# A 16x16 block inversion with its diagonal blocks gathered on VectorE instead of TensorE, and its broadcast rows read from PSUM

## What was changed

Gather, selection and copies.

- `blocks_by_lane` and `lane_pick` go. In `key_products`, VectorE multiplies each half of the scaled matrix in PSUM by the block mask into `tt` and then reduces it over the blocks into `diag16`. ScalarE's copy of the gathered blocks goes.
- `pick16`, the zeroing of part of `diag16` and the start of `inv16` move into `picks` on VectorE, after `taps(7, 8)`; GpSimd made `pick16` before.
- `inv16` lies in SBUF instead of bank 7.
- The six groups of broadcast rows come in another order and use bank 7 too. Two of them (`spA`, `spB`) are copied to SBUF by ScalarE; `eliminate` reads the other four from PSUM. The copies stand ahead of `activated(12)`.
- Nine elimination steps instead of seven stand ahead of `taps(15)`; the use of `hq` stands between steps 8 and 9; `in_blocks(1)` comes after `taps(16)`, and a copy of the small chunk's block goes.

```diff
-SPREAD = {"sp0": (0, 9), "sp1": (1, 8), "sp2": (2, 7), "sp3": (3, 6), "sp4": (4, 5), "sp5": (10, 11, 12, 13, 14)}
+SPREAD = {"spA": (4, 5), "spB": (10, 11, 12, 13, 14), "sp1": (1, 8), "sp3": (3, 6), "sp0": (0, 9), "sp2": (2, 7)}
...
+        inv16 = at("inv16", [P, 3 * HN, BLOCK], area_r)
-        inv16 = banks[7][:, 0:3 * HN * BLOCK].rearrange("p (a i) -> p a i", i=BLOCK)
...
-                  ("kk1", (4, 5)), ("toks_b", (7,)), ("kk2", (6, 7)), ("kk0", (5,)), ("cd", (4,)), ("inv", (7,)),
-                  ("sp0", (4,)), ("sp1", (6,)), ("sp2", (5,)), ("sp3", (4,)), ("sp4", (6,)), ("sp5", (5,)), ("hq", (5,)), ("fI1", (4, 5)), ("fI2", (6, 7)),
+                  ("kk1", (4, 5)), ("toks_b", (7,)), ("kk2", (6, 7)), ("kk0", (5,)), ("spA", (4,)), ("spB", (6,)),
+                  ("sp1", (5,)), ("sp3", (7,)), ("sp0", (4,)), ("sp2", (6,)), ("hq", (5,)), ("fI1", (4, 5)), ("fI2", (6, 7)),
...
# GpSimd
-            remainders(a_in_ahead, a_in_ahead + SLOTS)
-            pool.wait_ge(masks_filled, 1)
-            pool.tensor_tensor(pick16[:], lower16[:].unsqueeze(1).broadcast_to([P, BLOCK - 1, P]),
-                               eye16[:, 0:BLOCK - 1].unsqueeze(2).broadcast_to([P, BLOCK - 1, P]), ALU.mult) \
-                .then_inc(spread_ready, 1)
-            remainders(a_in_ahead + SLOTS, UNITS)
+            remainders(a_in_ahead, UNITS)
...
# TensorE
-            def blocks_by_lane():
-                claim("cd")
-                for c in (1, 2):
-                    pe.wait_ge(mt_ready, 2 * c)
-                    for half in range(2):
-                        for g in range(P // 32):
-                            own, col = slice(32 * g, 32 * g + 32), 32 * g + BLOCK * half
-                            dst = banks[4][own, P * (c - 1):P * c].rearrange("p (h i) -> p h i", i=BLOCK)
-                            ins = mm(dst, lane_pick[own, half], cb[c]["mt"][own, :, col:col + BLOCK], start=(half == 0), stop=(half == 1))
-                ins.then_inc(stage_done, 1)
             def spread_rows():
-                pe.wait_ge(spread_ready, 2)
+                pe.wait_ge(spread_ready, 4)
                 read_out("kk0")
-                read_out("cd")
...
             a_in(12, 13)
-            blocks_by_lane()
             a_in(13, 14)
             spread_rows()
             a_in(14, 17)
             pe.wait_ge(ksq_ready, 2 * HN)
             head_rows("hq", ksq, 0, N2, N2)
             a_in(17, 19)
+            pe.wait_ge(uu_ready, 1)
+            flip("fI1", 1, "uu")
             pe.wait_ge(uu_ready, 2)
-            flip("fI1", 1, "uu")
-            pe.wait_ge(uu_ready, 3)
             flip("fI2", 2, "uu")
...
# ScalarE
             activated(11)
             squared(11)
-            act.wait_ge(stage_done, DONE["cd"])
-            fn(diag16[:, 0:2 * HN], banks[4][:, 0:2 * P].rearrange("p (a i) -> p a i", i=BLOCK), ACT.Copy).then_inc(taken[4], 1)
             tap3(13)
             rounded(13)
+            for i, name in enumerate(("spA", "spB")):
+                act.wait_ge(stage_done, DONE[name])
+                b, n = BANKS[name][0], (504, 360)[i]
+                fn(spread[:, i, 0:n], banks[b][:, 0:n], ACT.Copy).then_inc(taken[b], 1)
             activated(12)
             squared(12)
-            for i, name in enumerate(SPREAD):
-                act.wait_ge(stage_done, DONE[name])
-                b, n = BANKS[name][0], 504 if i < 5 else 360
-                fn(spread[i][:, 0:n], banks[b][:, 0:n], ACT.Copy).then_inc(taken[b], 1)
             tap3(14)
...
# VectorE, key_products
-                    ins.then_inc(mt_scaled, 1)
-            def identities():
+                    link(ins)
+                    by_block = B["tt"][:, heads].rearrange("p h (b i) -> p h b i", i=BLOCK)
+                    own = block_of[:].unsqueeze(1).unsqueeze(3).broadcast_to([P, n, P // BLOCK, BLOCK])
+                    v.tensor_tensor(by_block, src.rearrange("p h (b i) -> p h b i", i=BLOCK), own, ALU.mult) \
+                        .then_inc(mt_scaled, 1)
+                if c:
+                    dve.wait_ge(mt_scaled, 2 * c)
+                    v.tensor_reduce(diag16[:, HN * (c - 1):HN * c], B["tt"][:].rearrange("p h (b i) -> p h i b", i=BLOCK),
+                                    AX.X, ALU.add).then_inc(spread_ready, 1)
+            def picks():
+                dve.wait_ge(masks_filled, 1)
+                v.tensor_tensor(pick16[:], lanes(lower16[:], BLOCK - 1),
+                                eye16[:, 0:BLOCK - 1].unsqueeze(2).broadcast_to([P, BLOCK - 1, P]), ALU.mult) \
+                    .then_inc(spread_ready, 1)
                 v.memset(diag16[:, 2 * HN:], 0.0).then_inc(spread_ready, 1)
-                dve.wait_ge(taken[7], TURN["inv", 7])
-                link(v.tensor_copy(inv16, lanes(eye16[:], 3 * HN)))
+                link(v.tensor_copy(inv16[:], lanes(eye16[:], 3 * HN)))
...
# VectorE, eliminate: a step reads spread (SBUF) for spA and spB, else the bank
+                    if kept is None:
+                        dve.wait_ge(stage_done, DONE[name])
+                        src = banks[b]
+                    else:
+                        dve.wait_ge(taken[b], TURN[name, b] + 1)
+                        src = spread[:, kept]
...
# VectorE, order
             taps(7, 8)
+            picks()
...
             key_products(1, 1)
             key_products(2, 2)
             taps(10)
-            identities()
             key_products(0, 3)
             taps(11, 12, 13)
             eliminate(0, 3)
             taps(14)
-            eliminate(3, 7)
+            eliminate(3, 9)
             taps(15)
-            eliminate(7, BLOCK - 1)
-            v.tensor_copy(cb[0]["uu"][0:CN0], inv16[0:CN0, 2 * HN:]).then_inc(uu_ready, 1)
-            in_blocks(1)
             dve.wait_ge(stage_done, DONE["hq"])
             v.tensor_scalar(tok[:, 9], banks[5][0:HN, 0:N2], 1e-6, P * 1e-6, ALU.add, ALU.mult).then_inc(taken[5], 1)
+            eliminate(9, BLOCK - 1)
             taps(16)
+            in_blocks(1)
             in_blocks(2)
-            dve.wait_ge(uu_ready, 3)
-            dve.sem_inc(taken[7], 1)
             taps(17, 18)
             flipped("fI1", 1, "tt")
             flipped("fI2", 2, "tt")
```

More of the change, by code:

```diff
@@ L131, in bass_two_blocks @@
         block_of = sb("block_of", [P, P // BLOCK])
-        lane_pick = sb("lane_pick", [P, 2, 2 * BLOCK])
         lower16 = sb("lower16", [P, P])
@@ L243, in bass_two_blocks @@
         N01 = CN0 + P
-        cb = [dict(uu=at("uu0", [P, HN, CN0], area_r + 1024), dd=at("dd0", [P, HN, CN0], area_r + 1536),
+        inv16 = at("inv16", [P, 3 * HN, BLOCK], area_r)
+        cb = [dict(uu=inv16[:, 2 * HN:], dd=at("dd0", [P, HN, CN0], area_r + 1536),
                    kdc=at("kdc0", [P, HN, P], area_x), vb=at("vb0", [P, HN, P], area_x + 4096))]
@@ L258, in bass_two_blocks @@
         pick16 = at("pick16", [P, BLOCK - 1, P], area_a + 17536)
-        spread = [at(f"spread{i}", [P, 512], area_x + 2048 * i if i < 4 else area_a + 25216 + 2048 * (i - 4)) for i in range(6)]
+        spread = at("spread", [P, 2, 512], area_x)
         diag16 = at("diag16", [P, 3 * HN, BLOCK], arena + 41984)
@@ L469, in bass_two_blocks @@
         BANKS = dict(STAGES)
-        DONE = {name: i + 1 for i, name in enumerate(n for n, _ in STAGES if n != "inv")}
+        DONE = {name: i + 1 for i, (name, _) in enumerate(STAGES)}
         TURN = {}
@@ L1398, in new_values @@
                 if c == 0:
-                    pe.wait_ge(uu_ready, 1)
+                    pe.wait_ge(uu_ready, 2)
                 else:
@@ L2561, in _ @@
             v.tensor_reduce(eye16[:], ident[:].rearrange("p (b i) -> p i b", i=BLOCK), AX.X, ALU.add)
[L2562 to L2565, removed]
             v.tensor_reduce(block_of[:], ident[:].rearrange("p (b i) -> p b i", i=BLOCK), AX.X, ALU.add)
@@ L3085, in eliminate @@
                     n, (name, o_) = BLOCK - 1 - k, SPREAD_AT[k]
[L3086 to L3089, removed]
+                    b, kept = BANKS[name][0], ("spA", "spB").index(name) if name in ("spA", "spB") else None
+                    if kept is None:
[4 more added lines that the diff above has]
+                        src = spread[:, kept]
+                    link(v.tensor_tensor(term16[:, :, 0:n], src[:, o_:o_ + 3 * HN * n].rearrange("p (a n) -> p a n", n=n),
+                                         inv16[:, :, k:k + 1].broadcast_to([P, 3 * HN, n]), ALU.mult))
+                    if kept is None and k == SPREAD[name][-1]:
+                        dve.sem_inc(taken[b], 1)
                     link(v.tensor_tensor(inv16[:, :, k + 1:], inv16[:, :, k + 1:], term16[:, :, 0:n], ALU.add))
```

## What the kernel has to compute

```python
qkv, z, b_raw, a_raw = split(h @ w_in)                  # the linear "a_in", 32 tiles of 128 columns
qkv = silu(causal_dwconv(qkv, conv_w))                  # four taps over positions
q, k, v = heads(qkv); q = l2norm(q) * 128 ** -0.5; k = l2norm(k)
...
m = where(strict, einsum("bhnid,bhnjd->bhnij", k_beta, k) * decay, 0.0)
a_mat = eye(CHUNK) + m
u = triangular_solve(a_mat, v_beta, left_side=True, lower=True)
w = triangular_solve(a_mat, k_beta * exp(g)[..., None], left_side=True, lower=True)
...                                                     # scan over the chunks with u and w
```

## Where the time went without the edit

| | us |
|---|---|
| median of 3 runs | 1282.75 |
| lowest, highest | 1281.55, 1282.98 |
| the profiled execution's own time | 1282.98 |
| its span in the profile | 1281.2 |
| TensorE busy | 1257.2 (98%) |
| VectorE busy | 719.1 (56%) |
| ScalarE busy | 711.4 (56%) |
| GpSimd busy | 882.1 (69%) |

### One profiled run, no edit

How to read it: one execution, slowest core, us unless ns; L and a number is a source line. 1 busy time by engine, 2 the same in 40 slices (tenths; PEclk the granted TensorE clock), 3 DMA queues, 4 the chain that set the end, 5 groups by cost and what they waited for, 6 DMA issues and landing times.

```text
span 1281.2 us, 26319 instructions
## 1 busy us (share of the span) xinstructions
PE 1257.2 (98%) x9155; PEld 1166.8 (91%) x9155; DVE 719.1 (56%) x1661; ACT 711.4 (56%) x1283; POOL 882.1 (69%) x387
## 2 busy tenths in 40 slices
PE   9999999999999999999899999999999999999997
PEld 3688899999988898898799999999999999999986
DVE  3989861142487773275763246555633766555633
ACT  3656644554666665476532347666755556666743
POOL 0457957578869888964432227888788887888795
PEclk9999999999999999999998989999999999999999
DMA  9985255356646655733322115555566555555562
GB/s 371 401 338 197 83 199 166 123 154 189 187 132 206 190 174 179 212 107 110 99 82 67 50 49 173 180 176 181 154 185 192 175 182 156 191 181 179 158 194 76
DMA packets 66020, 217.71 MB, mean 170 GB/s; under 512 B 9896, under 2 KB 17320, under 8 KB 62608
## 3 DMA queue, kind: packets, MB, share of 16 engines
q1 hardware_dynamic: 65936, 216.56, 52.9%
HBM read 215.48 MB, written 1.05 MB: 169 GB/s over the span
## 4 chain that ended last, share of the span: by engine, by line
issue 37%; POOL 37%; PE 22%; ACT 1%; POOLq 1%; DVE 1%; DMA 1%; ACTq 0%; DVEq 0%; SPq 0%
POOL w_lo L644 36%; PE bank L757 10%; PE bank L1090 5%; PE bank L849 3%; PE bank L858 1%; PE bank L853 1%; POOL w_lo L651 1%; DMA w_raw<-in_s 1%; ACT w_hi L1619 0%; POOLq L641 0%; PE bank L695 0%; PE bank L700 0%; ACT h L1619 0%; PE bank L696 0%; POOLq L643 0%
## 5 line engine op out<-in xcount | busy, mean ns | idle before, releaser
L644 POOL TENSOR_TENSOR w_lo<-w_raw,w_hi 128x1024 fp32r<-128x1024 f32 x340 | 814.5, 2407 | 361.4 <-ACT w_hi L1619 360.4
L1619 ACT ACTIVATE w_hi<-w_raw 128x1024 fp32r<-128x1024 f32 (+1 forms) x372 | 378.1, 1020 | 125.5 <-PE bank L858 40.9
L757 PE MATMUL bank<-a_hi,w_hi 128*128 128x264 f32 (+3 forms) x704 | 200.5, 285 | 0.1
L757 PE MATMUL bank<-a_hi,w_lo 128*128 128x264 f32 (+3 forms) x704 | 200.2, 284 | 0.0
L757 PE MATMUL bank<-a_lo,w_hi 128*128 128x264 f32 (+3 forms) x704 | 199.9, 284 | 0.0
L734 PE MATMUL bank<-a_parts,w_hi 128*128 128x256 f32 x960 | 173.8, 284 | 0.2
L734 PEld LDWEIGHTS bank<-a_parts,w_hi 128*128 128x128 f32 x960 | 149.7, 192 | 1.0 <-ACTq L1876 0.5
L734 PE MATMUL bank<-a_parts,w_lo 128*128 128x256 f32 x480 | 135.8, 283 | 0.0
L757 PEld LDWEIGHTS bank<-a_hi,w_hi 128*128 128x128 f32 x704 | 132.8, 189 | 0.4 <-DVE a_lo L3500 0.3
L757 PEld LDWEIGHTS bank<-a_lo,w_hi 128*128 128x128 f32 x704 | 132.9, 189 | 0.1
L757 PEld LDWEIGHTS bank<-a_hi,w_lo 128*128 128x128 f32 x704 | 132.9, 189 | 0.0
(11 more groups left out here) (521 smaller groups left out, 2793.4 us busy)
## 6 DMA issues: line engine op xcount, KB each, us to landing
w_raw<-in_s SPq DMA_DIRECT2D x284, 512.0 KB, 3.6
w_raw<-in_down SPq DMA_DIRECT2D x48, 512.0 KB, 3.5
adaw<-in_w_ada SPq DMA_DIRECT2D x16, 1024.0 KB, 10.4
w_raw<-in_down SPq DMA_DIRECT2D x24, 384.0 KB, 3.1
adab<-in_w_ada_first SPq DMA_DIRECT2D x8, 1024.0 KB, 8.9
ctxt<-in_ctx SPq DMA_DIRECT2D x1, 1024.0 KB, 11.3
x<-in_x SPq DMA_DIRECT2D x1, 1024.0 KB, 15.2
out_h<-h SPq DMA_DIRECT2D x4, 256.0 KB, 2.6
```

Of the source, the lines that this page charges most:

```text
L644: pool.tensor_tensor(w_lo[:, s], w_raw[:, s], w_hi[:, s].bitcast(F32), ALU.subtract) \
L757: ins = mm(banks[bank][:, tk], w_[:, s, k], x_[:, k, tk], start=(m == 0), stop=(m == 3 * KD - 1))
L1619: return nc.scalar.activation(out_, in_, f, **kw)
```

## A guess before measuring

The prediction took TensorE to bound this stretch, stopping only where the inversion's chain is late. Delays to broadcasts, hq and kq1, net of small matmuls removed, summed to 4 to 5 us: 1287.0 us, range 1283.3 to 1290.0.

## Timing with the edit

The kernel now needs 1.3% more time.

The changed kernel took 1297.92 us (median of 4 runs, 1296.90 to 1298.95) against 1282.87 us before: a ratio of 1.0131, 95% interval 1.0113 to 1.0148. It is slower by 15 us by the medians and by about 17 us by the ratio, and the time lies above the predicted range.

The account below looks back on a forecast made before the run.

Parts of the forecast that it names:

- the waits of TensorE ahead of the broadcasts, of hq and of what follows: TensorE's waits for the inversion's chain: 0.51 us before the row broadcasts, 2.31 before hq, 0.58 before kq1; their growth decides.
- its sum: Net slowdown expected from later broadcasts, hq and kq1 on TensorE: 4 to 5 us, with nothing behind giving it back.
- end 1.3 us late: Row broadcasts begin near 611.3 us, but their last two groups need banks ScalarE empties near 617, ending about 1.3 us later.
- The reductions: Two VectorE reductions in the gather behind the key products, priced by the 1208 ns row at 2.4 us together.
- the 611.3 us of the prediction: Time in the span near which TensorE's row broadcasts were still expected to begin.
- Two more steps ahead of the taps that feed hq: Two more elimination steps before taps(15), behind the delayed taps(10); hq was put at 631, 2.6 us later.
- VectorE standing still while hq ran: VectorE waits for hq, 3.83 us long, with six steps left; kq1 starts near 645 instead of 640.75.
- The other side: Short multiplies and reductions leave the three waits unchanged; 1.07 us of small matmuls and part of 0.51 us won, 1281.3 us.
- nothing behind this stretch gives time back: After kq1, every later step follows TensorE, so the 4 to 5 us lost would not be recovered.

## Looking back

### Why the prediction was wrong

The prediction had the direction and the place right, the waits of TensorE ahead of the broadcasts, of hq and of what follows, and gave 1287.0 us with a range up to 1290.0 us; measured were 1297.92 us. About half of the loss came from a term that it put at nothing, VectorE operations that waited for GpSimd; the rest, from gather and order, came to about twice its sum, in part because TensorE ran matmuls at its lower clock.

**The main cause was left out.** The prediction priced the elimination steps by their lengths of before and gave the move of the running inverse from PSUM to SBUF no price. With the inverse in SBUF, additions and some multiplies of the elimination, and both `in_blocks`, read two inputs from SBUF, and such an operation stood still until GpSimd's running subtraction had ended: three steps took 1.67, 2.50 and 2.46 us and ended 0.26 to 0.32 us behind a subtraction, and the two `in_blocks` took 6.10 us. When GpSimd's subtractions were put behind the ninth step and behind `in_blocks`, with nothing else changed, the same operations took 0.46, 0.43, 0.41 and 2.35 us, and the kernel took 1289.87 us, a ratio of 1.0062 instead of 1.0131. Moving the inverse to SBUF alone in the kernel before cost 6.1 us (1287.11 us, ratio 1.0048, 1.0033 to 1.0063). So it is two fifths to somewhat over half of the loss of the changed kernel: in the profiled executions 10.4 of the 18.3 us by which the stretch of TensorE from the small chunk's key products (kk0) to the first level of the inversion outwards grew (44.58 us before, 62.85 after, 52.43 with GpSimd's work put later), and 7.8 us by the kernel with the inverse put back in PSUM (55.03). Put alone into the kernel before, the move cost about as much as the gather alone did (6.1 and 7.4 us, with overlapping intervals), so which of the two is larger by itself is not settled.

The Trainium skill's "SBUF — State Buffer" says in the section "Who interferes with whom" that a VectorE instruction with two SBUF inputs contends with a GpSimd instruction that reads SBUF, and that one with at most one SBUF input (outside the two-port modes) does not; by its section "Summary: rules for kernel authors" the second of the two to issue is blocked until the first has finished. By these rules the three steps end just behind the subtractions; the traces agree, with 0.26 to 0.32 us from the end of the one to the end of the other, and with 0.45 us for a multiply of 288 elements that read one input from PSUM while a subtraction ran.

**A late VectorE became a slow TensorE too.** The prediction let the matmuls keep their lengths, 3.83 us for hq (the 16 matmuls over the squares of the queries). TensorE stood still from 628.0 to 637.5 us of the span ahead of hq, and hq then took 6.22 us. The granted clock in stretches of TensorE after (stretch, its length, busy us and instructions of PE, granted clock, DMA share, GB/s):

```profile
611.80:615.00 3.20, 3.19 (x12) 0.50 0.00 0
...
628.00:637.00 9.00, 0.00 (x0) 0.73 0.43 155
637.00:640.50 3.50, 3.01 (x7) 0.50 0.00 0
640.50:643.70 3.20, 3.20 (x11) 0.71 0.00 0
643.70:648.00 4.30, 4.30 (x36) 1.00 0.00 0
652.00:658.00 6.00, 3.67 (x17) 0.55 0.54 171
```

The level was 1.2 GHz at the start of hq, behind 9.5 us of standing still, rose within hq, and was 2.4 GHz from 643.7 us. It was 1.2 GHz in the first 3.2 us of the row broadcasts too, and again for most of the flips (transposes) of `uu` (0.55 from 652 to 658 us). Before, hq at the full clock took 3.83 us behind a wait of 2.31 us. The longer waits were paid for once more in this way, by 2.4 us at hq, 1.7 us at the broadcasts (7.19 instead of 5.53 us) and 2.3 us at the flips and the products behind them: 6.3 of the 18.3 us. The length of the wait right ahead does not decide it alone: with the gather alone moved, hq waited 2.30 us, as before, and still took 5.52 us, at 0.50 from 634 to 637 us.

The broadcasts also show a part that came out near by luck: the prediction had them end 1.3 us late through waits for ScalarE's copies, and they ended 2.0 us late (619.00 instead of 616.98 us), with no wait listed between their matmuls but 1.7 us of lower clock.

**The reductions were mis-sized.** The prediction took 1.2 us for each, from a multiply of 1024 elements per partition; each took 1.93 to 1.95 us, 1.5 us more for the two. The Trainium skill's "VectorE: DVE Perf Modes", section "Rules for kernel authors", calls `tensor_reduce` the slowest operation of the engine and advises to restructure where it lies on the hot path; the trace agrees in kind, as it took 1.95 us against 1.21 us for the multiply of the same 1024 elements. The 1.5 us are only a part of what the gather cost. With the gather alone moved to VectorE, the kernel took 7.4 us more than before (ratio 1.0058, 1.0036 to 1.0080): TensorE waited 2.60 us ahead of the broadcasts instead of 0.51, and 1.38 us between their groups for ScalarE's copies, and then ran the broadcasts in 7.48 us instead of 5.53 and hq in 5.52 us instead of 3.83. In the changed kernel the broadcasts began at 611.81 us, 0.4 us later than before, near the 611.3 us of the prediction; what it missed there is how long they ran.

**Gather and order were seen, and priced at half.** Two more steps ahead of the taps that feed hq, and VectorE standing still while hq ran, were in the sum. The order alone cost 4.5 us (ratio 1.0035, 1.0019 to 1.0050), with a wait ahead of hq that was 1.5 us longer and an hq that was 1.7 us longer. But the sum of 4 to 5 us was meant for gather and order together, and these two, with the long waits for GpSimd gone, cost about 10 us (1293.22 us, ratio 1.0076, 1.0053 to 1.0098, with the inverse back in PSUM) or 8 us (1289.87 us, ratio 1.0062, with GpSimd held back). In the profiled execution of the latter TensorE's waits in this stretch grew by 5.3 us, 4.2 us without the 1.07 us of small matmuls that went, which is near the sum; another 3.2 us were broadcasts of 7.17 and an hq of 5.43 us, at a granted clock of 0.57 from 610 to 614 us and of 0.52 from 631 to 634.5 us. The clock is the term that the sum lacked. The two kernels also differ in ScalarE's copies, four more in the first; what each of those costs was not measured.

**The other side** of the prediction, that the 1.07 us of the 32 small matmuls of the gather would be won, did not come: TensorE's waits grew by far more than that. Nor did the statement hold that nothing behind this stretch gives time back: behind the first level the changed kernel was 2.5 us shorter, with the same 4907 matmul instructions busy for 616.82 us instead of 619.53, at a mean granted clock of 0.99 instead of 0.98.

### What to carry to other kernels

Before moving a tile between PSUM and SBUF, count the SBUF inputs of every VectorE operation that touches it, and lay GpSimd's timeline beside VectorE's: such an operation can cost most of the length of GpSimd's operation on top (here up to 2.1 us on 0.4, with subtractions of 2.4 us). The wait was in no list of waits here, it showed as a longer instruction, so look for operations of one shape with very different lengths. On a chain that a busy TensorE waits for, a wait can cost more than its length: behind 9.49 us the 16 matmuls of hq took 6.22 us at the lower clock, behind 2.31 us in the kernel before 3.83 us at the full one. Price the matmuls behind a wait at either level.

### What was not expected of the hardware

The 288-element multiply that read one input from PSUM ran in 0.45 us inside a GpSimd subtraction, and the 288-element addition right behind it, with both inputs in SBUF, took 1.67 us. The blocking may go both ways: GpSimd's subtraction that began at 651.45 us, inside `in_blocks`, took 2.67 us instead of 2.34 to 2.44; that is one row, and no run tested it. A reduction of 128x1024 to 128x128 with its inputs 16 elements apart took 1.95 us, 1.6 times the multiply of the same size.
